# Quarter-wise gate and up weights in a mixture-of-experts step: the chain of one quarter among the next quarter's products

**Profiler page.** How to read it: one execution, slowest core, us unless ns; L and a number is a source line. 1 busy time by engine, 2 the same in 40 slices (tenths; PEclk the granted TensorE clock), 3 DMA queues, 4 the chain that set the end, 5 groups by cost and what they waited for, 6 DMA issues and landing times.

```text
span 1423.0 us, 21274 instructions
## 1 busy us (share of the span) xinstructions
PE 1331.9 (94%) x8377; PEld 750.6 (53%) x8377; DVE 456.7 (32%) x1075; ACT 283.5 (20%) x609; POOL 27.9 (2%) x68
## 2 busy tenths in 40 slices
PE   8999899999999999999989889898898989989987
PEld 6877676778885443543433425334243443535455
DVE  3666868662235120220211202112020220202224
ACT  4645453534022100100100001000010000101024
POOL 3000000000000000000000000000000000000000
PEclk9999999999999999999999999999999999999999
DMA  7425244554868999999999999999999999999941
GB/s 219 138 90 154 91 125 148 152 209 126 323 217 351 402 420 422 420 421 420 422 420 420 421 422 421 421 421 421 421 421 421 420 415 420 421 422 421 419 154 31
DMA packets 123131, 463.23 MB, mean 326 GB/s; under 512 B 11141, under 2 KB 70046, under 8 KB 75310
## 3 DMA queue, kind: packets, MB, share of 16 engines
q1 hardware_dynamic: 106837, 452.99, 79.8%
q10 hardware_dynamic: 16193, 8.84, 2.2%
HBM read 455.78 MB, written 6.68 MB: 325 GB/s over the span
## 4 chain that ended last, share of the span: by engine, by line
PE 63%; DMA 15%; SPq 11%; DVE 5%; issue 3%; ACT 2%; ACTq 0%; POOL 0%; DVEq 0%; POOLq 0%
PE bank L1213 16%; PE bank L1260 12%; DMA ring<-in_w_gate_up 12%; SPq L622 11%; PE bank L1020 10%; PE bank L1152 5%; PE bank L1281 4%; PE bank L1067 3%; PE bank L1101 2%; PE bank L1335 2%; DMA late<-in_w_gate_up 2%; DMA dedicated<-in_w_gate_up 2%; PE bank L1199 1%; DVE lent L2010 1%; PE bank L1238 1%
## 5 line engine op out<-in xcount | busy, mean ns | idle before, releaser
L1213 PE MATMUL bank<-ring,lent 128*64 128x512 f32 (+1 forms) x1832 | 379.1, 595 | 44.1 <-DMA ring<-in_w_gate_up 44.1
L1213 PEld LDWEIGHTS bank<-ring,lent 128*64 128x64 f32 (+1 forms) x1832 | 121.8, 131 | 275.7 <-issue 275.2
L1020 PE MATMUL bank<-lent,ring 128*128 128x264 f32 x896 | 229.0, 397 | 5.1 <-DVE big L2030 1.6
L1260 PE MATMUL bank<-ring,lent 128*64 128x512 f32 (+1 forms) x928 | 184.3, 595 | 0.0
L1020 PEld LDWEIGHTS bank<-lent,ring 128*128 128x128 f32 x896 | 161.7, 191 | 40.4 <-issue 10.2
L2182 DVE TENSOR_SCALAR big<-bank 128x512 f32<-128x512 f32 x32 | 20.6, 686 | 409.2 <-PE bank L1213 409.2
L1260 PEld LDWEIGHTS bank<-ring,lent 128*64 128x64 f32 (+1 forms) x928 | 56.4, 129 | 106.8 <-issue 101.3
L1692 ACT ACTIVATE big<-big 128x512 f32<-128x512 f32 x32 | 19.5, 630 | 468.0 <-DVE big L2182 468.0
L1152 PEld LDWEIGHTS bank<-st,big 88*128 88x128 f32 x768 | 87.0, 192 | 13.6 <-issue 12.2
L1152 PE MATMUL bank<-st,big 88*128 88x128 f32 x768 | 90.3, 277 | 0.6 <-ACT pair_space L1689 0.5
L2200 DVE TENSOR_TENSOR xT<-xT,bank 128x264 f32<-128x264 f32 x128 | 55.0, 429 | 101.8 <-PE bank L1281 100.3
(11 more groups left out here) (436 smaller groups left out, 1352.3 us busy)
## 6 DMA issues: line engine op xcount, KB each, us to landing
ring<-in_w_gate_up SPq DMA_DIRECT2D x205, 1024.0 KB, 21.8
ring<-in_w_down SPq DMA_DIRECT2D x100, 1024.0 KB, 23.5
ring<-in_w_in SPq DMA_DIRECT2D x28, 1024.0 KB, 5.6
dedicated<-in_w_gate_up SPq DMA_DIRECT2D x13, 1024.0 KB, 23.8
dedicated<-in_w_down SPq DMA_DIRECT2D x9, 1024.0 KB, 24.1
late<-in_w_gate_up SPq DMA_DIRECT2D x8, 1024.0 KB, 23.0
outputs<-in_w_gate_up SPq DMA_DIRECT2D x7, 1024.0 KB, 26.4
lent<-in_w_gate_up SPq DMA_DIRECT2D x7, 1024.0 KB, 23.6
```

The source lines that it names most:

```text
L1020: last = mm(b[:, 0:T], w[:, k, o:o + P], aT[:, k, :], start=k == 0, stop=k == KD - 1)
L1213: last = mm(bank[t][lo:hi, :], x_slots[:, c, lo:hi], w, start=False, stop=c == KD - 1)
L1260: last = mm(bank[4 + t][lo:hi, :], hT[:, m, lo:hi], w, start=m == 0, stop=m == KD - 1)
```

**Timings so far.**

| | us |
|---|---|
| median of 3 runs | 1425.36 |
| lowest, highest | 1422.98, 1426.63 |
| the profiled execution | 1425.09 |
| its span, first to last instruction | 1423.0 |
| TensorE busy | 1331.9 (94%) |
| VectorE busy | 456.7 (32%) |
| ScalarE busy | 283.5 (20%) |
| DMA: bytes, mean rate | 463.23 MB, 326 GB/s |

**Reference program.**

```python
logits = x2d @ w_router + b_router
top_v, top_i = lax.top_k(logits, 4)
gates = sum(one_hot(top_i, 32) * softmax(top_v)[..., None], axis=1)
for e in range(32):
    gu = x2d @ w_gate_up[e] + b_gate_up[e]        # 1024 -> 2048 columns
    gate = minimum(gu[:, :1024], 7.0)
    up = clip(gu[:, 1024:], -7.0, 7.0)
    hid = (up + 1.0) * (gate * sigmoid(1.702 * gate))
    ye = hid @ w_down[e] + b_down[e]              # 1024 -> 1024
    out = out + gates[:, e:e+1] * ye
```

**Modification.** The weights are laid out anew on the host, outside of the time. A pair c now holds, for quarter q = c // 2 of the columns (256 gate and the same 256 up columns), 512 of the 1024 rows: both chunks of the pair make their four products into the one bank q, and behind every second pair a bank is complete. The chain runs in four quarters of 256 columns. TensorE's transposes of quarter q - 1 stand behind the second pair of quarter q. The scatter of the group before moves to behind pairs 0 and 1, four products each. In group 0 the second half of the gathered tokens is needed by pair 1 instead of pair 4, and chunks 2 and 3, instead of 12 and 13, lie in the two places that are used once. The nine warming products of the last group become two. The last scatter writes eight different banks.

```diff
-BEFORE = {20: [17], 21: [18], 25: [3, 4], 26: [7, 8], 32: [0, 1], 33: [2, 5], 34: [6, 19]}
+BEFORE = {20: [17], 21: [18], 25: [13, 4], 26: [7, 8], 32: [0, 1], 33: [12, 5], 34: [6, 19]}
...
-SCATTER_BANKS = [4, 5, 6, 7, 2, 3, 6, 7]
+SCATTER_BANKS = [4, 5, 6, 7, 4, 5, 6, 7]
+LAST_BANKS = [1, 6, 7, 0, 2, 3, 4, 5]
+QUARTER_COLS = 256
...
+        for i, name in zip((2, 3), ONCE):
+            j = home_of.index(name)
+            home_of[i], home_of[j] = home_of[j], home_of[i]
...
-                        src = w_gu[e, c * P:(c + 1) * P, :]
+                        src = w_gu[e, c]
...
-                    for t in range(4):
+                    q, half = divmod(c, 2)
+                    for k in range(4):
                         for i, (x, lo, hi) in enumerate(tiles):
-                            w = weights(sems, n, 2 * c + x, t * 512)
-                            last = mm(bank[t][lo:hi, :], x_slots[:, c, lo:hi], w, start=False, stop=c == KD - 1)
+                            w = weights(sems, n, 2 * c + x, k * 512)
+                            last = mm(bank[q][lo:hi, :], x_slots[:, 4 * half + k, lo:hi], w, start=False,
+                                      stop=half == 1 and k == 3)
...
+                    if not first and c < 2:
+                        if c == 0:
+                            pe.wait_ge(sm["y_ready"], n * 2)
+                        scatter(sm, n - 1, 4 * c, 4 * c + 4)
+                    if (end or ple) and c >= 2:
...
+                        down_bias(c - 2) if end else per_layer(c - 2)
+                    if half == 1 and c > 1:
+                        hidden_rows(sm, n, q - 1)
...
-                    pe.wait_ge(sm["y_ready"], n * 2)
-                    keep_warm(bank[4], 9)
...
+                    keep_warm(bank[4], 2)
+                hidden_rows(sm, n, 3)
+                gated_by_slot(sm, n)
...
+            def hidden_rows(sm, n, q):
+
+                pe.wait_ge(sm["hid"], n * 4 + (q + 1))
+                rows_of = gbuf[:, QUARTER_COLS * q:QUARTER_COLS * (q + 1)].rearrange("s (p two) -> s two p", two=2)
+                for k in range(2):
+                    last = tr(bank[q][:, k * P:(k + 1) * P], rows_of[:, k, :], ident[:])
+                last.then_inc(sm["ht_filled"], 1)
...
+                for q in range(4):
+                    g, u, gs = quarter(gbuf, q), quarter(ubuf, q), quarter(gsig, q)
+                    dve.wait_ge(sm["chunk_used"], at * RING + 4 * (q + 1))
+                    v.tensor_scalar(g, bank[q][:, 0:QUARTER_COLS], LIMIT, None, ALU.min).then_inc(sm["gate_in"], 1)
+                    then(v.tensor_scalar(u, bank[q][:, QUARTER_COLS:512], LIMIT, -LIMIT, ALU.min, ALU.max))
+                    dve.wait_ge(sm["gate_sig"], n * 4 + (q + 1))
+                    then(v.tensor_tensor(gs, gs, g, ALU.mult))
+                    v.scalar_tensor_tensor(g, u, 1.0, gs, ALU.add, ALU.mult).then_inc(sm["hid"], 1)
...
+def laid_out(name, x):
+
+    if name == "w_gate_up":
+        x = x.reshape(NE, 2, 4, P, 2, 4, QUARTER_COLS).transpose(0, 5, 1, 3, 2, 4, 6)
+        return x.reshape(1, NE, KD, P, CHUNK_COLS)
```

More of the change, by code:

```diff
@@ L1205, in group @@
                         gates_to_rows()
-                    elif opening and c == 4:
                         pe.wait_ge(sm["x_ready"], 2)
@@ L1284, in last_scatter @@
             def last_scatter(sm, end):
[L1285 removed]
                 pe.wait_ge(sm["spread"], end)
[L1287 to L1290 removed]
+                pe.wait_ge(sm["h_ready"], end * 4)
+                pe.wait_ge(s["bd_added"], KD)
+                for i in range(KD):
+                    if i in (0, 4):
+                        pe.wait_ge(sm["y_ready"], end * 2 - (1 if i == 0 else 0))
+                    mm(bank[LAST_BANKS[i]][:, 0:T], y[:, i * P:(i + 1) * P], spread,
+                       start=True, stop=True).then_inc(sm["sc_filled"], 1)
             def gates_to_rows():
```

137 lines of the change are left out of this document (57 added, 80 removed).

**Predicted.** The stream of weight loads, about 420 GB/s without gaps, was taken as the bound, with TensorE late at the end. Stream 11.5 us later less 5.4 gained at the end is 6.1 over 1425.1: 1431.2 us, range 1426 to 1435.

**Outcome.** The kernel now needs 0.55% more time.

The changed kernel is slower by 0.55%, about as much as a measurement of this kernel can tell and a little more:

| | before | after |
|---|---|---|
| median, us | 1424.84 (5 runs) | 1433.66 (5 runs, four of them 1431.37 to 1435.03) |
| ratio, 95% interval | | 1.0055 [1.0043, 1.0067] |
| profiled execution, its span | 1425.1, 1423.0 | 1433.7, 1431.9 |
| first gate and up pair of group 0 starts | 436.45 | 438.17 |
| last weight chunk landed | 1359.21 | 1375.89 |

A forecast was written before the change was run, and what follows sets the result against it.

The forecast's parts named there:

- The wait in group 0: Behind group 0's fourth gate and up pair, TensorE waits 10.2 us for VectorE's chain of quarter 0; bounds 9 to 12.
- The clock: After the stop in group 0, TensorE runs at half speed for 4.86 us, losing 2.4 us; bounds 0 and 3.4.
- The second rival: Group 0's clock holds or the tail is spared low clock: 2.4 us less, 1428.8 us; both, 1426.4; chance 0.17.
- The issue behind the first down pair: In group 0, the load waiting for the first down pair goes out at 491.6 us instead of 477.81, 13.8 late.
- The landing of that load: Queue dry, so group 0's load lands 4.7 us after issue, at 496.3 instead of 484.8: whole stream 11.5 us later.
- the bound of 13.8 us: Upper bound of the weight stream's delay: the load in group 0 still takes 7.0 us to land, as before.
- The stream behind it: Groups 1 to 14: TensorE's 53.4 us a group stays under 59.8 us of stream; counted as nothing.
- the third rival: One-bank products or the scatter between pairs make groups longer than 59.8 us of stream; 1440 at 0.55 us a pair; chance 0.06.
- The end, down pairs: Last group: earlier chain, last down pair waits for its landing and ends at 1363.0 instead of 1368.4 us, gaining 5.4.
- The end, behind them: Last scatter behind the down pairs: no gain in the sum; bounds allow 2.4 us of clock and 0.5 earlier start.
- The gate weights: Layer-embedding gate's last load lands at 1382.3 us against a need at 1385.5: hidden, 3 us left.
- The first rival: Group 0's wait costs nothing: stream 1.1 us later, end 5.4 sooner, 1420.8 us; chance 0.08.

The follow-up runs named there:

- E1: Changed kernel, but in group 0 alone the transposes of quarters 0 to 2 stand behind the gather with quarter 3's; 1420.87 us, 0.9957 of before.
- E4: Changed kernel with 20 warming products between pair 3 and the transposes of quarter 0 in group 0; 1430.61 us, 1.0030 of before.
- E12: E2 with the last scatter ahead of the branch for a second pass instead of in both its arms; 1420.17 us, 0.9953 of before.
- E8: Changed kernel with 24 more small VectorE copies between the placing of the experts and the masks of group 0; 1435.42 us, 1.0069 of before.
- E9: E2 with seven more warming products at the start of the program, which moves all later code; 1425.84 us, 0.9995 of before.
- E11: Kernel before the change with seven fewer warming products at the start of the program; 1423.23 us, 0.9985 of before.
- E2: E1 without the swap of places: chunks 12 and 13 again lie in the two places used once; 1419.30 us, 0.9950 of before.
- E5: E2 with the last scatter written as before the change (its banks, one wait for both halves of the outputs); 1418.86 us, 0.9954 of before.
- E10: E7 with seven fewer warming products at the start of the program; 1419.62 us, 0.9956 of before.
- E6: E2 with a wait for ScalarE's copies and seven warming products between the last down pair and the branch; 1424.90 us, 0.9993 of before.
- E7: E2 with nine warming products in the last group instead of two, as before the change; 1422.73 us, 0.9984 of before.

**Why the prediction was right, and where it was off.**

The forecast was 1431.2 us, slower, with a range of 1426.0 to 1435.0 that holds the measured 1433.7 us; the sum was 6.1 us over the profile of before, and 8.9 were measured there, 1.7 of them in the first stage. Point by point:

- **The wait in group 0.** Forecast 10.2 us, ended by VectorE, behind the fourth pair. Measured 10.26 us, by VectorE. Both of its ends were right from the first pair: TensorE through at 17.7 us (17.85 forecast), the rows ready at 28.0 (28.05 forecast). Shown as the cause by E1.
- **The clock.** Forecast 2.4 us lost. Measured 2.8 us, with a clock that came back 5.9 us after the restart instead of 4.86. E4 took the price away and returned 2.8 us at the issue and 3.1 in the median. The second rival, in which the clock holds in group 0, did not come; E4, which holds it there by other means, took 1430.6 us where that rival has 1428.8.
- **The issue behind the first down pair.** Forecast 13.8 us late, measured 14.25; the difference is the clock's 0.4.
- **The landing of that load: the step that missed.** The prediction had the queue dry and let the load land 4.7 us after its issue, where the kernel before had needed 7.0. It took 7.1, so this landing moved by 14.3 us where 11.5 stood in the sum. The queue was not yet dry: the last load ahead landed at 495.75 us, 2.0 us behind the issue at 493.77, much as before, where it landed 2.85 us behind the issue (480.66 against 477.81). The two dips of the transfers are alike as well: their slices below 421 GB/s give an estimate of 1.7 us lost in each. So there was nothing to gain against before. In the 12 profiles with an issue 1.8 to 3.2 us ahead of that landing, the load took 4.8 us from its issue (E12) to 7.1 (after, E8), and the 4.7 stands at the edge of that; what decides it stays open. But the stream does not follow this one landing. From the issue to the last landing of all it took 880.7 to 882.6 us in these 12; E12's early landing had 876.4 us behind it and the changed kernel's late one 875.0. The stream moves with the issue, and the bound of 13.8 us, which held the landing at 7.0, was the better value.
- **The stream behind it.** Forecast as fixed. It took 0.6 us more from that landing to the last one, within the scatter of the 14 profiles: the third rival, a group longer than its 59.8 us of stream, has a DMA share of 1.01 against it in every window up to 1340 us.
- **The end, down pairs.** Forecast 5.4 us, with the last pair started by its landing. Measured 9.22 - 3.79 = 5.4 us, and the landing is named in the row.
- **The end, behind them.** Forecast nothing, with up to 2.9 us in the bounds. Measured 2.35 us, and by E9 to E11 these are not the change's but the place of its code. A partner with one stop is E11, and against it the change costs 1.0055 / 0.9985, 0.7%, about 10 us. Even that pair is not quite even: from the last product to the end E11 takes 49.6 us and the changed kernel 52.2, since the latter's stop is 1.0 us longer and the clock falls behind it.
- **The gate weights.** Forecast to be hidden, with 3 us left. They landed at 1387.41 us and were used at 1388.28, 0.9 us left, since the scatter ended sooner than the sum had it.
- **The first rival**, a wait that costs nothing, did not come: the loads already issued had run out at 464 us, and the pair that frees the next places began only at 466.78. With the wait taken away, E1 and E2 took 1420.87 and 1419.30 us, near its 1420.8. That is in part luck: counted from the first pair, E1's stream was 2.2 us later where the rival has 1.1, and its tail 7.8 us shorter where the rival has 5.4.

The stream was mis-sized by 3.5 us (15.0 against 11.5): 2.4 of the landing, 0.45 of the issue, 0.6 on the way. With the front's 1.7 us, less the 2.35 us that the place of the code gave, that makes the 2.8 us between 6.1 and 8.9. That the headline number is nearer than its terms is luck: the place of the code hid most of what the landing had wrong.

The version to keep is E2, or E1, E5, E10 or E12, which no interval tells from it: quarters in 15 groups, and in group 0 the rows behind the gather. It is 0.5% faster than the kernel before (0.35% against E11) and 1% faster than the change.

**What to carry to other kernels.**

A change that runs the same way in every pass of a loop has to be costed in the first pass by itself: there an engine that is idle in all others was still busy with work that nobody waited for, and a wait of 10 us, with the low clock behind it, cost the whole stream 12.7 us of the 15 that it lost. Ask first how far ahead the loads are at that place, since in every later group the same early chain was free. And before a few microseconds behind a branch are put down to a change, move the code by as many instructions elsewhere and see whether they go.

**What the runs showed of the hardware.**

- **The place of TensorE's code.** The stop at the branch ahead of the last scatter was 2.3 to 3.3 us (1.8 in E6, 5.0 in E9). With the code at another place a second one of 2.2 to 2.6 us (4.7 in E7) stood right behind it, beside a further 16384-byte packet of instructions. Seven products at the program's start moved the time by -0.15% (seven fewer, E11) to +0.45% (seven more, E9).
- **The clock.** After a stop of 10.26 us TensorE ran at 1.2 GHz for 5.9 us more, after one of 15.35 us for 3.2 us, and products of 9.2 us in the gap kept it at 2.4 GHz. The longer stop had the shorter aftermath, so in this pair the price did not grow with the stop.
- **The table load of ScalarE** took 1.28 us and its sigmoid began 1.30 us after its start, with no drain in between, as in the earlier trace rows. The Trainium skill, ScalarE: Activation LUTs, section What ACT_TABLE_LOAD costs, has a drain of some 1380 ns beside the load; the rows have none here, where ScalarE had been idle for 17.8 us.
- **A queue that is about to run dry.** A 1 MB load issued about 2 us before the last one ahead of it lands came 2.55 us (E12), 3.8 (E2) or 5.1 us (after) behind that landing, while one issued over 5 us ahead came 2.35 to 2.5 behind. The last landing of the stream did not follow these differences. No run here isolates their cause.
- **The first stage** moved by some 4 us between profiles of programs that start alike, with a low clock of 0, 3.4 or 6.8 us at 158 to 184 us. Two profiles should be lined up behind such a stage before they are compared: here it holds 1.7 of the 8.9 us.
